# Expert weights laid out per partition in HBM, and 30 discarded fp32 column-group products ahead of the expert loop

### What is the reference?

```python
def moe_swiglu(h, w_router, w_gate, w_up, w_down):
    ...
    logits = (ht @ w_router).astype(jnp.float32)
    top_vals, top_idx = lax.top_k(logits, TOP_K)
    gates = jax.nn.softmax(top_vals, axis=-1)
    ...
    g = lax.ragged_dot(xs, w_gate, group_sizes)
    u = lax.ragged_dot(xs, w_up, group_sizes)
    y = lax.ragged_dot(jax.nn.silu(g) * u, w_down, group_sizes)
    y = y * gates.reshape(-1)[order][:, None].astype(y.dtype)
    out = jax.ops.segment_sum(y, tok, num_segments=t)
```

### What does the change do?

The host rearranges the three expert weight arrays ahead of the launch, so that the 16 KB which one partition takes of one item are contiguous, and the load of an item reads one block of 2 MB. Before, a gate or up item was read in pieces of 2 KB and a down item in pieces of 4 KB. The same bytes go to the same places of the slot. Apart from that, 30 fp32 products are added on TensorE between `idle_products(5, 4)` and the loop. Each uses 32 columns of the array, their results go to bank 5 and nobody reads them.

```diff
+            def column_groups():
+
+                pe.wait_ge(bank_free[5], uses[5])
+                for n in range(3):
+                    for j in range(4):
+                        mm(PS[5][32 * j:32 * j + 32, :], lhsT=ident[:, 32 * j:32 * j + 32], rhs=XS[:, j // 2, j % 2 * 512:(j % 2 + 1) * 512],
+                           start=True, stop=True, skip_group_check=True)
+                for n in range(2):
+                    for j in range(3):
+                        mm(PS[5][32 * j:32 * j + 32, :], lhsT=ident[:, 32 * j:32 * j + 32], rhs=XS[:, 0, 0:512],
+                           start=True, stop=True, skip_group_check=True)
+                    for c in range(2):
+                        mm(PS[5][96:P, c * 256:(c + 1) * 256], lhsT=ident[:, 32 * c:32 * c + 32], rhs=XS[:, 0, 768:D],
+                           start=True, stop=True, skip_group_check=True)
+                    for j in range(3):
+                        mm(PS[5][32 * j:32 * j + 32, 0:256], lhsT=ident[:, 32 * j:32 * j + 32], rhs=XS[:, 0, 512:768],
+                           start=True, stop=True, skip_group_check=True)
+                    mm(PS[5][96:P, 0:256], lhsT=ident[:, 64:96], rhs=XS[:, 0, 768:D], start=True, stop=True, skip_group_check=True)
...
             idle_products(5, 4)
+            column_groups()
...
-                if kind == "d":
-                    src = w["l1_moe_w_down"][bass.ds(e, 1), c * 512:(c + 1) * 512, :].rearrange("e (k p) n -> p (e k) n", p=P)
-                    sp.dma_start(slot.rearrange("p (k n) -> p k n", n=D), src).then_inc(full[e_slot(q)], 16)
-                else:
-                    src = w["l1_moe_w_gate" if kind == "g" else "l1_moe_w_up"][bass.ds(e, 1), :, c * 512:(c + 1) * 512] \
-                        .rearrange("e (k p) n -> p (e k) n", p=P)
-                    sp.dma_start(slot.rearrange("p (k n) -> p k n", n=512), src).then_inc(full[e_slot(q)], 16)
+                name = {"g": "l1_moe_w_gate", "u": "l1_moe_w_up", "d": "l1_moe_w_down"}[kind]
+                src = w[name][bass.ds(e, 1), c].rearrange("e p x -> p (e x)")
+                sp.dma_start(slot, src).then_inc(full[e_slot(q)], 16)
...
+    laid = dict(inputs)
+    for name in ("l1_moe_w_gate", "l1_moe_w_up"):
+        a = _np.asarray(inputs[name]).reshape(NE, KT, P, NC_E, 512)
+        laid[name] = a.transpose(0, 3, 2, 1, 4).reshape(NE, NC_E, P, SLOT)
+    a = _np.asarray(inputs["l1_moe_w_down"]).reshape(NE, NC_E, 4, P, D)
+    laid["l1_moe_w_down"] = a.transpose(0, 1, 3, 2, 4).reshape(NE, NC_E, P, SLOT)
```

More of the change, by code:

```diff
@@ L2261 @@
     for name in _INS:
-        a = _np.ascontiguousarray(inputs[name])
+        a = _np.ascontiguousarray(laid[name])
         arrays["in_" + name] = a
```

### What did one profiled run look like?

The page is one execution under the profiler, slowest core; times in us unless marked ns, Lnnn a source line. Parts: engine busy times, 40 slices in busy tenths (PEclk is TensorE's granted clock), DMA queues, the critical chain, the costliest instruction groups (busy, mean ns, idle before and its releaser), DMA issues.

```text
span 1415.8 us, 20009 instructions
## 1 busy us (share of the span) xinstructions
PE 1393.3 (98%) x7562; PEld 1165.3 (82%) x7562; DVE 1149.6 (81%) x1153; ACT 965.2 (68%) x938; POOL 104.5 (7%) x122
## 2 busy tenths in 40 slices
PE   7999999999999999999999999999999999999998
PEld 4687899998868788888888888888888888888886
DVE  6885555555777998998898898899889889889985
ACT  5356544443775877877877787787787778777773
POOL 1743000000200500000000000000000000000110
PEclk9999999999999999999999999999999999999999
DMA  8447799543336899999999999999999999999991
GB/s 237 154 75 290 249 346 349 205 163 126 119 120 238 300 397 393 393 396 397 386 392 388 375 376 394 376 365 396 383 364 392 385 372 377 394 377 365 371 370 57
DMA packets 200900, 445.97 MB, mean 315 GB/s; under 512 B 18482, under 2 KB 27568, under 8 KB 200752
## 3 DMA queue, kind: packets, MB, share of 16 engines
q1 hardware_dynamic: 199008, 440.13, 85.4%
q0 software_dynamic: 1280, 4.20, 1.1%
q10 hardware_dynamic: 560, 0.94, 0.3%
HBM read 421.69 MB, written 21.01 MB: 313 GB/s over the span
## 4 chain that ended last, share of the span: by engine, by line
PE 90%; ACT 2%; ACTq 1%; issue 1%; DVE 0%; DVEq 0%
PE bank L442 81%; PE bank L464 3%; PE bank L721 1%; PE bank L546 1%; ACTq L1045 1%; PE bank L672 1%; PE bank L647 1%; ACT work L1441 0%; ACT w_hi L1606 0%; PE bank L929 0%; PE bank L690 0%; PE bank L950 0%; PE bank L905 0%; PE bank L470 0%; PE bank L699 0%
## 5 line engine op out<-in xcount | busy, mean ns | idle before, releaser
L2096 DVE TENSOR_TENSOR w_lo<-ring,w_hi 128x2048 fp32r<-128x2048 f32 x336 | 764.5, 2290 | 94.0 <-ACT w_hi L1606 92.6
L1606 ACT ACTIVATE w_hi<-ring 128x2048 fp32r<-128x2048 f32 x336 | 640.1, 1918 | 119.4 <-PE bank L442 117.2
L442 PE MATMUL bank<-w_hi,xg_hl 128*128 128x512 f32 x1792 | 557.0, 392 | 0.0
L442 PEld LDWEIGHTS bank<-w_hi,xg_hl 128*128 128x128 f32 x1792 | 332.8, 188 | 67.2
L442 PE MATMUL bank<-w_lo,xg_hl 128*128 128x512 f32 x896 | 349.4, 390 | 0.0
L442 PE MATMUL bank<-w_hi,at_hl 128*128 128x512 f32 x896 | 277.5, 391 | 0.0
L442 PEld LDWEIGHTS bank<-w_lo,xg_hl 128*128 128x128 f32 x896 | 168.1, 188 | 35.7
L442 PEld LDWEIGHTS bank<-w_hi,at_hl 128*128 128x128 f32 x896 | 167.0, 188 | 34.0
L442 PE MATMUL bank<-w_lo,at_hl 128*128 128x512 f32 x448 | 174.5, 390 | 0.0
L1969 DVE TENSOR_TENSOR fpart_hl<-ring,fpart_hl 128x1024 fp32r<-128x1024 f32 x66 | 80.5, 1224 | 75.1 <-ACT fpart_hl L1511 74.9
L442 PE MATMUL bank<-ht_hl,fpart_hl 128*128 128x256 f32 x1056 | 128.0, 283 | 0.0
(11 more groups left out here) (269 smaller groups left out, 1039.6 us busy)
## 6 DMA issues: line engine op xcount, KB each, us to landing
ring<-in_l_moe_w_gate SPq DMA_DIRECT2D x56, 2048.0 KB, 9.3
ring<-in_l_moe_w_up SPq DMA_DIRECT2D x56, 2048.0 KB, 9.2
ring<-in_l_moe_w_down SPq DMA_DIRECT2D x56, 2048.0 KB, 9.2
ring<-in_l_ffn_w_gate SPq DMA_DIRECT2D x5, 2048.0 KB, 13.7
ring<-in_l_ffn_w_up SPq DMA_DIRECT2D x5, 2048.0 KB, 16.6
ring<-in_l_ffn_w_down SPq DMA_DIRECT2D x5, 2048.0 KB, 15.5
buckets<-work SPq DMA_DIRECT2D x17, 512.0 KB, 16.4
results<-work SPq DMA_DIRECT2D x17, 512.0 KB, 12.6
```

The source lines that it names most:

```text
L442: last = mm(p, lhsT=xs[a], rhs=ws[b], start=start and q == 0, stop=stop and q == 2, **kw)
L1606: ac(w_hi(n), at(e_slot(q) * SLOT + j * HALF, HALF), ACT.Copy).then_inc(S("hi"), 1)
L2096: tt(LO[e_slot(q)][:, j * HALF:(j + 1) * HALF], at(e_slot(q) * SLOT + j * HALF, HALF), w_hi(n).bitcast(fp), ALU.subtract).then_inc(S("lo"), 1)
```

### How long did it take before?

| what | before |
|---|---|
| time, median of three runs | 1416.61 us |
| span of the profiled execution | 1415.8 us |
| TensorE matmul busy | 1393.3 us (98%) |
| VectorE busy | 1149.6 us (81%) |
| ScalarE busy | 965.2 us (68%) |
| share of the end's chain on line 442 (the three products) | 81% |
| bytes moved by the main queue | 440.13 MB in 199,008 packets |
| SyncE's queue waiting for line 442 before a gate or up load (line 1122) | 585.1 us in 108 waits |
| the same before a down load (line 1118) | 235.9 us in 53 waits |
| a 2 MB expert load, from issue to landing | 9.2 to 9.3 us |
| one of the chain's stretches on line 442 in the loop | 72 products in 16.36 us |

### What was predicted before the run?

TensorE, busy throughout, was taken to bound the loop. Added products 5.6 us, less 1.0 us of vanished wait and perhaps 0.2 us at the start, gave 4.4 us more and 1421.0 us, range 1417.5 to 1424.0.

### What happened to the run time?

Change in run time: +0.35%.

The changed kernel took 1421.16 us (median of nine executions, 1420.52 to 1426.88), the kernel before 1417.82 us beside it (nine executions). The ratio is 1.0035, with a 95% interval of 1.0024 to 1.0046: slower, by 3.4 to 6.5 us. The two medians by themselves lie 3.3 us apart (a quotient of 1.0024), the two means 4.8 us.

The account below looks back on a forecast made before the run.

Parts of the forecast that it names:

- The layout was counted as zero: In the loop, weight loads wait for TensorE, so the new layout neither quickens the products nor saves time: zero.
- the rival by which larger pieces save each product 2 ns: In the loop, 2 ns off each of some 4000 products: 8 us, kernel near 1413 us; chance of faster 0.10.
- The loads' speed: In the loop, the new layout can shorten the weight transfers, which only ends in longer waits of SyncE.
- The products' time: Before the loop, added products push it back: three full rounds 2.8 us, two mixed 1.4 us each, 5.6 us.
- The 22 us that the products would have cost in turn: Slow-side case for the added products: column groups running one after another would take 22 us; no separate chance given.
- What comes back: At 473.05 us in the loop, TensorE's 1.01 us wait for VectorE should vanish as ScalarE and VectorE get ahead.
- The further 0.2 us that the forecast took off at the start: At the start, perhaps 0.2 us less cost, taken off the 4.6 us to give 4.4 us.
- The clock: Slow-side case for the added products: a clock at half speed would double their 5.6 us; no separate chance given.

### Why was the prediction right, and which of its terms were off?

The main cause is that the 30 added products stand in no wait. TensorE runs them between its last idle products and the loop's first product, with no gap on either side, for 5.3 us (455.79 to 461.09 us in the changed kernel). They put the loop back by 5.5 us, a later wait gives 1.3 us of it back, and the rest of the loop is bound by TensorE to the end. With the products added alone, the weights laid out as before, the kernel took 1.0028 times as long [1.0014, 1.0041], or 4.0 us more; with them issued twice, 1.0069 [1.0054, 1.0083], or 9.9 us more. Forecast were 4.4 us more and 1421.0 us, measured 1421.16 us. That these two times agree to 0.2 us is in part luck: the kernel before, run beside the changed one, took 1417.82 us and not the 1416.61 us from which the forecast started, and the measured difference is 3.3 us by the medians and 5.0 us by the ratio. The traces, with 4.1 us, bear the forecast out better than either.

Point by point:

- **The layout was counted as zero.** In the kernel before, TensorE was busy for every microsecond of the loop and the weight loads waited for it, so a shorter transfer had nobody to serve. Measured: 72 products take 16.35 to 16.38 us in every kernel run, with 199,008 packets or with 77,152 (the rival by which larger pieces save each product 2 ns asks for 16.22 us); the profiled executions of the layout alone took 972.8 and 972.9 us from the router's first product to the end, the kernel before 973.0 us. In time the layout alone measured 1.0018 [1.0005, 1.0031] in one series and 1.0006 [0.9991, 1.0022] in another. The first profiled execution of the layout alone lost its time before 120 us, where windows had a granted clock of 0.96 and 0.92, long ahead of the first expert load (377 us in the kernel before). So the zero is shown for the loop, and at equal clock. It isn't shown for the whole time: 11 of 24 executions with the layout alone had a mean granted clock of 0.995 or less, 5 of 53 of the unchanged kernel, and whether the layout causes that stays open.
- **The loads' speed.** Pieces of 2 and 4 KB moved 386 GB/s from 700 to 800 us, pieces of 16 KB 385 GB/s, both at the pace that TensorE asks for; the DMA share fell from 1.03 to 0.99. A load took 9.5 to 9.7 us from issue to landing where it had taken 9.2 to 9.3 us, so in this sense the transfers, which the forecast expected to be shorter if anything, weren't. The Trainium skill's page "DMA: Bandwidth & Descriptors" gives, in "Specifications", 512 bytes as the smallest transfer for line rate; both layouts lie above that, and the trace agrees that the old one was not short of bandwidth.
- **The products' time: 5.6 us forecast, 5.3 us measured, and the loop put back by 5.5 us.** As their own time this term was too large by 0.3 us. The forecast scaled 58 ns for a 128-column product in 32 columns of the array up to 512 columns; with that, each round of four was 0.93 us. Measured were 2.71 us for three rounds, 0.90 us each, and 5.3 - 2.7 = 2.6 us for the mixed ones where 2.8 us were forecast. That a fixed part of each short product had been scaled up with its columns is likely, but wasn't measured apart. The forecast had no term for the change to products of another form and back: from the start of the last idle products to the loop's first w_lo product (its third product) it took 1.35 us in the kernel before and 1.36 us with the layout alone, 6.85 us in the changed kernel, 6.86 us with the products alone and 12.02 us with them issued twice. One set puts the loop back by 5.5 us, two by 10.7 us, each time 0.2 us more than the products' own 5.3 and 10.5 us. With six products of the full array in their place it was 6.51 us, no more than their own 5.15 us. What makes up the 0.2 us wasn't tested. The missing 0.2 us offset most of the 0.3 us that were too much.
- **Side by side, not one after another.** The 22 us that the products would have cost in turn did not come: 30 products passed in 5.3 us, while six of the full array took 5.15 us. The Trainium skill's page "TensorEngine Tiling (Array Packing)" says in "Tiling Modes" that 128 rows by 32 columns makes four tiles and that tiles operate independently. The trace agrees: twelve products of 512 columns in 2.71 us, 0.23 us each, where one in the full array takes 5.15 / 6 = 0.86 us.
- **What comes back: 1.0 us forecast for this wait, 1.3 us measured.** In the first expert of the kernel before, TensorE waited until 473.05 us for VectorE's product of gate and up. In the changed kernel TensorE entered the loop 4.2 us later (461.02 against 456.79 us), VectorE began that product only 1.9 us later (474.24 against 472.32 us), and so it was there when TensorE asked for it. From the first w_lo product to the end of the loop (VectorE's first instruction behind it) all four profiled executions without added products took 948.6 us, all four with them 947.3 us. The forecast read the idle time of the matmul records, 1.01 us. The weight-load records of the same transposes showed 1.44 us before them; what came back lay between. The further 0.2 us that the forecast took off at the start did not show.
- **The clock.** It did not fall in the products: the window from 456.2 to 464 us had a granted clock of 1.00 in the changed kernel, and the second set in the doubled kernel took 5.2 us like the first.

Together: 5.6 - 1.0 - 0.2 = 4.4 us forecast; 5.5 - 1.3 = 4.2 us by the pieces, less 0.1 us by which the gather ahead of the loop was shorter in the changed execution (5.60 against 5.73 us), and 4.1 us between the two traces. The range of 1417.5 to 1424.0 us holds the median; two of the nine executions lay above it.

The measured ratio of 1.0035 lies above the 1.0029 that 4.1 us make, which its interval holds. Two of the nine executions of the changed kernel had a mean granted clock of 0.994 and 0.995 and took 1426.88 and 1425.36 us. The six with 0.997 or more have a median of 1420.9 us, 4.0 us above the 40 such executions of the unchanged kernel in the later series (1416.92 us).

### What carries over to other kernels?

Look for idle time of the engine at the very place where discarded work is put. Here there was none, the engine bounded the next stage, and the work cost its full time less one wait that stood behind it. That wait was given back once: the second set of the same products cost all of its 5.2 us. A difference of 0.2% between two medians isn't a cause until the trace shows it where the edit acts; from the router's first product to the end, the four executions without added products agreed to 0.2 us where spans of one unchanged kernel differed by 5.0 us. Even this measure needs a look at the clock: with the products alone it gave 2.0 us less than the whole change, because the gather ran at another clock. The stretch behind that, from the loop's first w_lo product to its end, agreed to 0.1 us among the four executions without added products and among the four with them.

### What did the runs show of the hardware?

- Profiled executions of one unchanged kernel had spans of 1415.8 and 1420.8 us. All of the difference lay ahead of the router's products (442.84 and 447.98 us), a part in which the second one had a granted clock of 0.91 from 40 to 80 us and 0.95 from 100 to 120 us. From there on they took 973.0 and 972.8 us.
- The gather ahead of the loop took 3.57 us in one execution and 5.45 to 5.73 us in the others. In the shorter one (450.08 to 453.65 us) the granted clock was 1.00, in the kernel before (450.42 to 456.18 us) 0.62. Both executions have windows at 0.50, half of full speed, the lower of TensorE's two levels, ahead of it: the shorter one from 447.0 to 448.5 us, after TensorE had been busy without a gap from 436 to 447 us, and the kernel before from 448.5 to 454 us, after 0.95 us without a matmul.
- The idle time that the records show ahead of an instruction differs by record: 1.01 us at the matmul and 1.44 us at its weight load, where 1.3 us came back when the wait was gone. The ends of pipelined matmuls are modelled.
- 60% fewer packets for the same bytes lowered the DMA share from 1.03 to 0.99, and a load took no less time from issue to landing: 9.2 to 9.9 us in the kernels with the new layout, 8.6 to 9.3 us in those with the old one.
